# Ten of twelve modulation rows: columns by a round trip through DRAM in place of TensorE products

**Trace summary.** The page is one execution under the profiler, slowest core; times in us unless marked ns, Lnnn a source line. Parts: engine busy times, 40 slices in busy tenths (PEclk is TensorE's granted clock), DMA queues, the critical chain, the costliest instruction groups (busy, mean ns, idle before and its releaser), DMA issues.

```text
span 2522.8 us, 37334 instructions
## 1 busy us (share of the span) xinstructions
PE 2063.3 (82%) x15513; PEld 1416.7 (56%) x15513; DVE 795.7 (32%) x1674; ACT 373.1 (15%) x851; POOL 333.0 (13%) x380
## 2 busy tenths in 40 slices
PE   4997899998788888889836998677878888988882
PEld 2445577778655556556523445666755555655551
DVE  1134345562321111111133465555241111111114
ACT  1002322220111111111100124111011111111110
POOL 0000233440011111111100000232001111111100
PEclk8997889998789999999977999788879999999996
DMA  7542222213249999999980122000036999999994
GB/s 305 215 152 73 84 95 96 69 69 105 92 154 412 390 403 394 407 410 398 397 338 34 67 84 76 1 2 10 8 124 221 415 397 403 401 403 403 385 385 180
DMA packets 122402, 571.21 MB, mean 226 GB/s; under 512 B 26352, under 2 KB 30064, under 8 KB 70768
## 3 DMA queue, kind: packets, MB, share of 16 engines
q1 hardware_dynamic: 85392, 496.07, 50.1%
q0 software_dynamic: 26624, 56.67, 5.9%
q10 hardware_dynamic: 10208, 15.95, 1.8%
HBM read 564.36 MB, written 46.20 MB: 242 GB/s over the span
## 4 chain that ended last, share of the span: by engine, by line
PE 55%; DMA 27%; DVE 10%; issue 3%; ACT 1%; PEld 1%; SPq 1%; ACTq 0%; PEldq 0%; POOL 0%; DVEq 0%; POOLq 0%
PE bank L648 51%; DMA ring<-in_exp_w_up 16%; DMA ring<-in_exp_w_down 7%; DVE arena L1810 5%; DMA mixed<-choice_rows 2%; PEld bank L648 1%; PE bank L1277 1%; DVE mixed L1810 1%; DVE hT L1815 1%; PE bank L793 1%; DVE xT L1818 1%; PE bank L897 1%; DMA rope<-in_rope 1%; SPq L356 1%; DMA ring<-in_exp_w_gate 0%
## 5 line engine op out<-in xcount | busy, mean ns | idle before, releaser
L648 PE MATMUL bank<-ring,arena 128*64 128x256 f32 (+4 forms) x5264 | 890.5, 434 | 148.4 <-DMA ring<-in_exp_w_up 65.7
L648 PEld LDWEIGHTS bank<-ring,arena 128*64 128x64 f32 (+2 forms) x5264 | 539.2, 151 | 445.4 <-issue 351.2
L1824 DVE COPY arena<-bank 128x512 f32<-128x512 f32 (+3 forms) x291 | 153.5, 532 | 828.3 <-PE bank L648 453.4
L648 PE MATMUL bank<-arena 64*64 64x64 f32 (+8 forms) x5972 | 335.4, 242 | 52.5 <-DVE arena L1810 37.1
L648 PEld LDWEIGHTS bank<-arena 64*64 64x64 f32 (+3 forms) x5972 | 300.1, 152 | 110.4 <-issue 80.4
L648 PE MATMUL bank<-ring,hT 128*128 128x512 f32 (+2 forms) x672 | 267.1, 555 | 20.3 <-DVE hT L1815 18.2
L648 PEld LDWEIGHTS bank<-ring,hT 128*128 128x128 f32 x672 | 127.3, 197 | 159.9 <-issue 138.8
L2620 POOL TENSOR_TENSOR arena<-arena,consts 64x256 f32<-64x256 f32 x144 | 113.4, 787 | 763.9 <-DVE arena L1824 388.7
L2634 POOL DMA_INDIRECT choice_rows<-arena x76 | 76.3, 1004 | 695.2 <-DVE arena L1824 695.2
L2628 POOL DMA_INDIRECT arena<-token_rows,arena x76 | 77.8, 1023 | 589.3 <-DVE arena L1814 558.5
L1818 DVE SCALAR_TENSOR_TENSOR arena<-bank,arena 128x256 f32<-128x256 f32 (+2 forms) x90 | 45.0, 500 | 343.1 <-PE bank L648 342.8
(11 more groups left out here) (169 smaller groups left out, 1429.2 us busy)
## 6 DMA issues: line engine op xcount, KB each, us to landing
ring<-in_exp_w_gate SPq DMA_DIRECT2D x128, 1024.0 KB, 10.2
ring<-in_exp_w_up SPq DMA_DIRECT2D x128, 1024.0 KB, 11.5
ring<-in_exp_w_down SPq DMA_DIRECT2D x128, 1024.0 KB, 11.8
ring<-in_mod_w SPq DMA_DIRECT2D x48, 1024.0 KB, 6.0
ring<-in_od_w_in SPq DMA_DIRECT2D x14, 1024.0 KB, 8.0
arena<-choice_rows POOLq DMA_DIRECT2D x4, 3072.0 KB, 14.2
ring<-in_ev_w_in SPq DMA_DIRECT2D x10, 1024.0 KB, 10.2
ring<-in_ev_w_out SPq DMA_DIRECT2D x4, 1024.0 KB, 4.8
```

Source lines behind the costliest of these rows:

```text
L648: return nc.tensor.matmul(out, lhsT, rhs, start=start, stop=stop, **kw)
L1824: return nc.vector.tensor_copy(out, a)
```

**Timings so far.**

| | before |
|---|---|
| time, median of 3 | 2524.35 us |
| span of the profiled execution | 2522.8 us |
| its TensorE matmul busy | 2063.3 us (82%) |
| VectorE, ScalarE, GpSimd busy | 795.7, 373.1, 333.0 us |
| chain that ended last: PE / DMA / DVE | 55% / 27% / 10% |
| longest parts of that chain | PE products 51%, waits for expert weights 16% and 7% |

**Task.**

```python
def adaln(cond, w, b):
    m = jax.nn.silu(cond) @ w + b
    return m.reshape(cond.shape[0], 6, D_MODEL)

def modulate(x, shift, scale):
    return x * (1 + scale) + shift
...
# each layer: h = modulate(rms_norm(x), row 0, row 1); x += row 2 * mixer(h)
#             h = modulate(rms_norm(x), row 3, row 4); x += row 5 * moe(h)
```

**Patch.** The rows 2 to 5 of layer 0 and all six of layer 1 are no longer turned on TensorE. After ScalarE has saved a row's four parts, SyncE stores them to a DRAM tensor by four transfers and, some pieces later in its stream, loads them back as columns into `mod_parts`; both waits stand in the stream that also issues the weights. VectorE adds the two parts of each conditioning and the bias, for layer 0 at the start of RWKV and for layer 1 at the start of layer 0's output projection. The modulation columns have a tensor for each layer now.

```diff
-        mods = sb("mods", [P, 6, J, 2])
-        next_mods = sb("next_mods", [P, 6 * J, 2])
+        mods_of = [sb(f"mods{l}", [P, 6, J, 2]) for l in range(LAYERS)]
+        mod_parts = sb("mod_parts", [P, 6, 4, J])
...
+        def row_moves():
+            first_after = {}
+            for s in range(2, 6):
+                m = at["mod", 0, s, 3]
+                late = at["mod", 1, 0, 0] + 2
+                first_after.setdefault(min(m + 6, late), []).append((move_row_out, 0, s))
+                first_after.setdefault(min(m + 8, late + 1), []).append((move_row_in, 0, s))
+            for s in range(5):
+                first_after.setdefault(at["mod", 1, s + 1, 3], []).append((move_row_out, 1, s))
+                back = at["mod", 1, s + 2, 1] if s < 4 else at["out", 0] + 2
+                first_after.setdefault(back, []).append((move_row_in, 1, s))
+            first_after.setdefault(at["out", 0] + 3, []).append((move_row_out, 1, 5))
+            first_after.setdefault(at["shared", 0], []).append((move_row_in, 1, 5))
+            return first_after
+        def row_count(l, s):
+            return s - 1 if l == 0 else 4 + s + 1
+        def move_row_out(sp, l, s):
+            buf = mod_rows[s % 2] if l == 0 else next_rows
+            sp.wait_ge(sem("mod_rows_saved"), 6 * l + s + 1)
+            for half in range(2):
+                for i in range(2):
+                    o = 64 * half + 32 * i
+                    sp.dma_start(mod_dram[l, s, 2 * i:2 * i + 2, 512 * half:512 * (half + 1)], buf[o:o + 2, :])\
+                        .then_inc(sem("mod_rows_out"), 16)
+        def move_row_in(sp, l, s):
+            sp.wait_ge(sem("mod_rows_out"), 64 * row_count(l, s))
+            if l == 1 and s == 2:
+                sp.wait_ge(sem("mods_ready"), 1)
+            sp.dma_start(mod_parts[:, s, :, :], mod_dram[l, s].rearrange("k (p j) -> p k j", j=J))\
+                .then_inc(sem("mod_rows_in"), 16)
...
+            moves = row_moves()
             for n, src in enumerate(pieces):
+                for move, l, s in moves.get(n, []):
+                    move(sp, l, s)
...
                     if l == 0:
-                        for s in owed:
-                            turn_mods(0, s, 7, 2 * J * s, mod_rows[s % 2]).then_inc(sem("mods_turned"), 1)
                         for s, q in mods_after(i):
...
-                    for s in owed:
-                        turn_mods(0, s, 7, 2 * J * s, mod_rows[s % 2]).then_inc(sem("mods_turned"), 1)
...
             def decay_sums(u):
...
-                if u:
-                    turn_mods(1, u - 1, 0, 2 * J, next_rows)
...
-                        turn_mods(1, u, 0, 2 * J, next_rows)
                         for k in range(TILES):
...
             def save_next_rows(u):
                 act.wait_ge(sem("mod_rows_ready"), 6 + u + 1)
+                if u:
+                    act.wait_ge(sem("mod_rows_out"), 64 * row_count(1, u - 1))
...
-                if s >= 2:
+                if 2 <= s < 4:
                     act.wait_ge(sem("mods_turned"), s - 1)
+                if s >= 4:
+                    act.wait_ge(sem("mod_rows_out"), 64 * row_count(0, s - 2))
...
-                        save_next_mods(u)
                         save_next_rows(u + 1).then_inc(sem("mod_rows_saved"), 1)
...
             def add_bias(l, a, b):
+                mods = mods_of[l]
+                flat = mods[:, a:b, :, :].rearrange("p s j c -> p (s j) c")
+                bias = along(mod_b[:, l, a:b, :].rearrange("p s j -> p (s j)"), 2)
+                if l == 0 and a == 0:
+                    link(tt(flat, bank[7][:, 2 * J * a:2 * J * b].rearrange("p (k c) -> p k c", c=2), bias, ALU.add))
+                else:
+                    dve.wait_ge(sem("mod_rows_in"), 16 * row_count(l, b - 1))
+                    for c in range(2):
+                        last = tt(mods[:, a:b, :, c], mod_parts[:, a:b, c, :], mod_parts[:, a:b, 2 + c, :], ALU.add)
+                    link(last)
+                    last = tt(flat, flat, bias, ALU.add)
...
-                    dve.wait_ge(sem("mods_turned"), 6)
-                    add_bias(0, 2, 6)
                 end_phase()
...
             def rwkv():
+                add_bias(0, 2, 6)
...
             def output_projection(l):
+                if l == 0:
+                    add_bias(1, 0, 6)
```

More of the change, by code:

```diff
@@ L237, in build @@
         wt_dram = nc.dram_tensor("routing_rows", [LAYERS, EXPERTS, NTOK], F32).ap()
+        mod_dram = nc.dram_tensor("modulation_rows", [LAYERS, 6, 4, D], F32).ap()
         C = {n: consts[:, i * P:(i + 1) * P] for i, n in enumerate(CONSTS)}
@@ L303, in piece_value @@
             return 16 * piece_count[n]
+        mod_rows = [arena[:, a:a + 512] for a in (16384, 16384 + 512)]
+        next_rows = params[:, 1408:1920]
         block = ctx.enter_context(nc.Block())
@@ L497, in build @@
         r_ec = [params[:, a:a + 8].rearrange("p (j h) -> p j h", j=4) for a in (6016, 6024)]
-        next_rows = params[:, 1408:1920]
         kk_of = lambda t: proj0[:, t, 0:512]
@@ L520, in build @@
         od_tmp, delta_tmp = attention[1].t1_t2[:, 512:1024], attention[1].t1_t2[:, 0:1024]
-        mod_rows = [arena[:, a:a + 512] for a in (16384, 16384 + 512)]
         m_w, m_sc, m_bi, m_mk, m_eq, m_t0, m_cum = (
@@ L703, in projection @@
                 k = 0
-                owed = []
                 for i, (a, b) in enumerate(EVEN_BLOCKS if l % 2 == 0 else ODD_BLOCKS):
@@ L728, in projection @@
                             mod_rows_part(0, s, 6, (q,))
-                        owed = rows_done_after(i)
                 if l == 0:
-                    for s in owed:
-                        turn_mods(0, s, 7, 2 * J * s, mod_rows[s % 2]).then_inc(sem("mods_turned"), 1)
                     for step in range(2):
@@ L1418, in save_rows @@
                 act.wait_ge(sem("mod_rows_ready"), s + 1)
-                if s >= 2:
+                if 2 <= s < 4:
                     act.wait_ge(sem("mods_turned"), s - 1)
+                if s >= 4:
+                    act.wait_ge(sem("mod_rows_out"), 64 * row_count(0, s - 2))
                 nc.scalar.copy(mod_rows[s % 2], bank[5 if s == 1 else 6][:, :]).then_inc(sem("mod_rows_saved"), 1)
-            def save_next_mods(s):
-                return nc.scalar.copy(next_mods[:, J * s:J * (s + 1), :],
-                                      bank[0][:, 2 * J:4 * J].rearrange("p (j c) -> p j c", c=2))
             def modulation(l):
@@ L1692, in output_projection @@
                 if l + 1 < LAYERS:
+                    act.wait_ge(sem("mod_rows_out"), 64 * row_count(1, 5))
                     load_params(l + 1)
@@ L1838, in add_bias @@
             def add_bias(l, a, b):
-                src = bank[7][:, 2 * J * a:2 * J * b] if l == 0 else next_mods[:, J * a:J * b, :].rearrange("p k c -> p (k c)")
-                link(tt(mods[:, a:b, :, :].rearrange("p s j c -> p (s j) c"), src.rearrange("p (k c) -> p k c", c=2),
-                        along(mod_b[:, l, a:b, :].rearrange("p s j -> p (s j)"), 2), ALU.add))
+                mods = mods_of[l]
[10 more added lines that the diff above has]
+                    if l == 0:
+                        last.then_inc(sem("mods_ready"), 1)
+                        dve.wait_ge(sem("mods_ready"), 1)
+                    else:
+                        link(last)
                 for which, s in ((0, 1), (1, 4)):
@@ L1849, in modulation @@
                 if l:
-                    end_phase()
-                    return add_bias(l, 0, 6)
+                    return end_phase()
                 link(nc.vector.memset(cond[:, :, :], 0.0))
@@ L1867, in norm @@
                     for c, a, b in ((0, 0, P), (1, P, NTOK)):
-                        last = ts(hT[:, j, a:b], squares[:, j, a:b], mods[:, 3 * which + 1, j, c:c + 1], ALU.mult,
-                                  mods[:, 3 * which, j, c:c + 1], ALU.add)
+                        last = ts(hT[:, j, a:b], squares[:, j, a:b], mods_of[l][:, 3 * which + 1, j, c:c + 1], ALU.mult,
+                                  mods_of[l][:, 3 * which, j, c:c + 1], ALU.add)
                 last.then_inc(sem("h_ready"), 1)
@@ L2375, in output_projection @@
                     for c, a, b in ((0, 0, P), (1, P, NTOK)):
-                        last = stt(xT[:, j, a:b], bank[j][:, a:b], mods[:, 2, j, c:c + 1], xT[:, j, a:b], ALU.mult,
+                        last = stt(xT[:, j, a:b], bank[j][:, a:b], mods_of[l][:, 2, j, c:c + 1], xT[:, j, a:b], ALU.mult,
                                    ALU.add)
@@ L2586, in experts @@
                         x = xT[:, j, t * P:(t + 1) * P]
-                        last = stt(x, bank[k][:, i * P:(i + 1) * P], mods[:, 5, j, c:c + 1], x, ALU.mult, ALU.add)
+                        last = stt(x, bank[k][:, i * P:(i + 1) * P], mods_of[l][:, 5, j, c:c + 1], x, ALU.mult, ALU.add)
                 last.then_inc(sem("x_ready"), 1)
```

**After the run.** Faster: a run takes 1.5% less time than it did.

The kernel takes 2489.22 us after the change (median of 4 runs, 2482.76 to 2490.49) against 2525.47 us before (4 runs, 2521.13 to 2528.15): ratio 0.9847, 95% interval 0.9829 to 0.9865, about 36 us less. The two profiled executions have spans of 2522.8 and 2488.7 us, 34.1 us apart, and these can be followed stage by stage.

The account below looks back on a forecast made before the run. TensorE in program order was taken to set the pace where the change acts; savings in projection, loop and last unit summed to 20.8 us, with about 1 us allowed for moved low-clock stretches; forecast 2504.5 us, range 2498 to 2513.

Parts of the forecast that it names:

- Own length of the turns: Projection and RWKV loop: each removed turn outside the last unit saves 2.02 us; four give 8.1 us, five give 10.1 us.
- The projection: Layer 0's input projection: four turns go for 8.1 us, plus 0.75 us of waiting and about 0.5 us of bias operations.
- a 0.75 us wait: Input projection: with the last turn removed, 0.75 us of waiting for ScalarE's save goes too.
- a bias step: Just before the input projection ends: two bias operations go, about 0.5 us with their links.
- The transfers and sums priced at nothing: Added transfers and short VectorE sums cost nothing: sums fall where VectorE waits, blocked pieces are needed ten or more microseconds later.
- About 1 us goes for moved low-clock stretches: Allowance of about 1 us for stretches of low TensorE clock being moved by the change.
- the sum of 20.8: Projection and RWKV loop: all savings from removing ten turns and their linked waits and bias operations, 20.8 us.
- 1.3 us for its turn: Last RWKV unit: the sixth loop turn saves only 1.3 us, because VectorE takes over soon after.
- The strongest way to end slower: RWKV loop: less TensorE work drops the granted clock from 0.93 to 0.80, adding 32 us, about 2536 us; slower overall 0.03.

**Why the prediction was right in direction and short by nearly half.**

**The measured outcome has two causes.** The kernel became 36 us faster, 34.1 us between the two profiled executions. The ten turns' own length, 10 x 2.02 = 20.2 us, is the part that was foreseen. The other main part is TensorE's clock in the RWKV loop: in the loop's units two to five, where only 8.1 us of turns were taken out, 19.2 us went, and the granted clock rose from 0.93 to 1.00. With the loop's thin turns put back alone, unused, these units took 198.06 us at 0.93 instead of 178.15 us at 1.00. With products of 64 columns instead of two, as many, with the same weights and nearly as long, they took 190.1 us at 0.97.

**Own length of the turns: right.** The forecast took 2.02 us for each turn outside the last unit, because TensorE takes its products in order and no wait there would fill the freed place. TensorE's waits in units two to five were 10.6 us before and 11.0 us after; nothing new was exposed.

**The projection: nearly right, with its clock left out.** Forecast 9.4 us (four turns, a 0.75 us wait, a bias step); measured 10.4 us, from 157.66 to 147.30 us. About 1.7 us of that is clock: behind one turn 16 products took 2.73 us before and 1.92 us after, and the next 16 took 7.98 and 7.13 us. With these four turns put back alone the first 16 took 2.78 us again and the loop started 9.7 us later; the span of that profiled execution was 8.6 us longer (2497.3 against 2488.7 us). The medians are 12.3 us apart, and the other 3.7 us were not traced.

**The transfers and sums priced at nothing: right.** VectorE's sums fall before 4.83 us of waiting for TensorE and beside transposes, and TensorE's idle time before the next block's weights was 0.28 us, against 0.29 us before.

**The step that failed: "About 1 us goes for moved low-clock stretches".** The clock was treated as something that is moved about, and a loss of 1 us was allowed for; of the 13 us that the sum of 20.8 lacks in the profiled executions most is clock that came back. In units two to five alone it is 19.2 - 8.1 = 11.1 us, with the granted clock up from 0.93 to 1.00, and in the projection about 1.7 us. Attention took 2.1 us less (0.67 to 0.72) and the first unit 1.3 us more, though a 2.0 us turn went (0.86 to 0.81). These two are not shown to come from the change: attention took 54.70 us with the loop's turns put back alone and 52.86 us in the changed kernel, with the same instructions up to there. In the last unit, where the forecast had 1.3 us for its turn, 2.6 us went. The strongest way to end slower was put on the clock as well, with the wrong sign: less TensorE work was to lower it, and in the loop's units two to five it rose with this work gone.

**The profile before had shown it.** There the four instructions behind a turn took 2.60 us in the second RWKV unit and 1.98 us in the fifth, and the 80 small ones after them 4.36 us against 2.78. Same products, same engine, no wait between them: that is a clock that fell right behind the turn, and part of the turn's price.

**How the clock's part divides.** From the thin to the wide turns (64 columns instead of two) units two to five lose 8.0 us (198.06 to 190.09): the clock stays low longer with the thin ones, 27.3 us at 1.2 GHz against 10.3 us, with as many instructions and weight loads and nearly the same length. Behind the second unit's turn it falls with two columns and not with 64; in the third unit it falls with both, for 10.3 and for 3.5 us. It does not follow every thin turn: in the kernel before it came in the second and third unit, in part in the fourth, and not in the fifth; with the turns put back alone, in the second and third, in part in the fifth, and not in the fourth. From the wide turns to nothing the units lose 11.9 us, 8.3 us of it the four turns' length (4 x 2.08) and 3.6 us the remaining 10.3 us of low clock: 6.8 us ahead of the turn's place in the second unit, and 3.5 us at its place in the third. These were there alike with the wide turns and with two dense products of 512 columns in each place, and absent with nothing there.

**What stays open.** Moving the loop by about 10 us changed nothing: 178.15 us both times with nothing there, 190.1 us both times with the wide turns. But each pair stood alike against the clock's own changes (its last rise came 21.3 us ahead of the units with nothing there, 29.6 and 29.7 us with the wide turns), so a shift against these was not tried. Thin and wide turns agree in it; thin turns and empty places do not (29.5 and 21.3 us), and the comparison of these two leans on the wide turns and the dense products, which gave 190.1 and 189.65 us after 29.6 and 23.1 us. Why the clock falls ahead of the turn's place too, when anything of 2 us stands in the unit before, stays open; a 1.58 us wait for VectorE stands just before it with and without, so that wait alone does not bring it.

**What to carry to other kernels.**

Price a piece of TensorE work by its own length and by the products behind it: look for the same group of products later in the loop, and if it takes up to twice as long behind the piece with no wait between, part of that may be the piece's price, too; putting the piece back alone tells. A busy TensorE is not one that keeps its clock: with the thin turns it was busy for all of a 10.3 us stretch that it ran at 0.50. Products that stream two columns against freshly loaded weights are the first to look at, and where their result is not urgent and transfers have room, a trip through DRAM can replace them. Read the granted clock by stage before forecasting: a stage below 1.00 may give back more than the instructions that are removed.

**What the runs showed of the hardware.**

TensorE's clock fell while it was busy. In the kernel with the thin turns put back, a turn kept TensorE busy for all of its 2.02 us, and the granted clock of the 9 us behind it was 0.62, with TensorE busy for 8.67 of them. In the third unit four products behind the turn took 3.78 us at a granted clock of 0.50, and the same four take 1.98 us at 1.00: the two levels, 1.2 and 2.4 GHz. The Trainium skill, page "TensorE: Matmul & The Clock Gate", Part 1, names the same two levels and lets the clock follow how busy the engine has been. On the levels the trace agrees; its section "HAM oscillation — how this bites in real kernels" describes falls that come from waits for transfers, and here the measurement decides otherwise: no wait for a transfer stood there, and busy time, as the profile counts it, did not keep the clock up.

The low stretches repeat. Units two to five took 178.15 us in two kernels that start them 9.7 us apart, and 190.09 and 190.13 us in two that start them 11.7 us apart, each with the same clock; in each pair the clock's last rise ahead of them stood equally far away (21.3 us, and 29.6 and 29.7 us).

A row's load back as columns, 4,096 values, landed 4.5 to 5.7 us after its issue (median 5.0 us, ten loads).
